# Order of the first loads, weight splits and products in a two-block transformer kernel

### Which function is being tuned?

```python
def rmsnorm(x, g):
    xf = x.astype(jnp.float32)
    y = xf * lax.rsqrt(jnp.mean(xf * xf, axis=-1, keepdims=True) + RMS_EPS)
    return (y * g.astype(jnp.float32)).astype(x.dtype)

def swiglu(x, w_gate, w_up, w_down):
    return (jax.nn.silu(x @ w_gate) * (x @ w_up)) @ w_down
...
        f = swiglu(rmsnorm(x, ffn1_pre_g[l]), ffn1_w_gate[l], ffn1_w_up[l], ffn1_w_down[l])
        x = x + 0.5 * rmsnorm(f, ffn1_post_g[l])
```

### What was edited?

The loads of x and of the first weight chunks alternate from the second block of x on. ScalarE and VectorE split the first two chunks directly behind the first and the second turned block, and the third before the third block is turned. The first half of the first chunk is computed as two quarters of 128 tokens, each waiting for its own block. The load of the mixer's constants moves behind the first conditioning sum.

```diff
--- before.py
+++ after.py
@@ -385,24 +385,32 @@
 
         i0 = at_i["chunk"]
         at_i["chunk"] += len(banks)
+
+        def part(c, t0, nt):
+            i, n, b, cols = i0 + c, plan[i0 + c][2], banks[c], slice(t0 * P, (t0 + nt) * P)
+            wh, wl = weight_part(m, "WH", i), weight_part(m, "WL", i)
+            w.wait_ge(*at("lo", i))
+            if t0 == 0:
+                clear(b)
+            for k in range(DK):
+                for tb in range(t0, t0 + nt):
+                    w.wait_ge(*at("H", r, tb, k // 4))
+                pe.matmul(PS[0:n, b, cols], wh[:, k, :], HH[:, k, cols], start=k == 0, stop=False)
+                pe.matmul(PS[0:n, b, cols], wh[:, k, :], HL[:, k, cols], start=False, stop=False)
+                ins = pe.matmul(PS[0:n, b, cols], wl[:, k, :], HH[:, k, cols], start=False, stop=k == DK - 1)
+                if t0 == 0 and r and c == 2 and k == 3:
+                    turn(r, 3)
+            if t0 + nt == 4:
+                ins.then_inc(*tick("pe", "mm", i))
+                free[b] = ("ev", i)
+
         for half in range(2):
-            for c, b in enumerate(banks):
-                i, n, cols = i0 + c, plan[i0 + c][2], slice(half * 256, half * 256 + 256)
-                wh, wl = weight_part(m, "WH", i), weight_part(m, "WL", i)
-                w.wait_ge(*at("lo", i))
-                if half == 0:
-                    clear(b)
-                for k in range(DK):
-                    w.wait_ge(*at("H", r, 2 * half, k // 4))
-                    w.wait_ge(*at("H", r, 2 * half + 1, k // 4))
-                    pe.matmul(PS[0:n, b, cols], wh[:, k, :], HH[:, k, cols], start=k == 0, stop=False)
-                    pe.matmul(PS[0:n, b, cols], wh[:, k, :], HL[:, k, cols], start=False, stop=False)
-                    ins = pe.matmul(PS[0:n, b, cols], wl[:, k, :], HH[:, k, cols], start=False, stop=k == DK - 1)
-                    if half == 0 and r and c == 2 and k == 3:
-                        turn(r, 3)
-                if half:
-                    ins.then_inc(*tick("pe", "mm", i))
-                    free[b] = ("ev", i)
+            for c in range(len(banks)):
+                if r == 0 and half == 0 and c == 0:
+                    part(c, 0, 1)
+                    part(c, 1, 1)
+                else:
+                    part(c, 2 * half, 2)
                 if half == 0 and c == 0:
                     turn(r, 2)
                 if half == 0 and r == 0 and c == 1:
@@ -1076,14 +1084,14 @@
     square_x(0, 1)
     w.wait_ge(*at("vec", 0))
     high_turned(0, 0)
+    highs(0)
     high_turned(0, 1)
-    highs(0)
+    highs(1)
     square_x(0, 2)
+    highs(2)
     high_turned(0, 2)
-    highs(1)
     square_x(0, 3)
     high_turned(0, 3)
-    highs(2)
     act(m["CA"][:, :], m["VT"][:, COL["c_2"]:COL["c_2"] + 8], ACT.Silu, "ca")
     ffn(0, 0)
 
@@ -1718,14 +1726,14 @@
     norm(0, 0)
     norm(0, 1)
     low_turned(0, 0)
+    lows(0)
     low_turned(0, 1)
-    lows(0)
+    lows(1)
     norm(0, 2)
+    lows(2)
     low_turned(0, 2)
-    lows(1)
     norm(0, 3)
     low_turned(0, 3)
-    lows(2)
 
     def later_vectors():
         c0, c1 = SIZES[1][0], sum(SIZES[3])
@@ -2326,10 +2334,11 @@
             row += n
     g.dma_start(m["IB"][:, :], A["mlstm_i_bias"].rearrange("a h -> h a")).then_inc(*tick("ib", n=16))
     g.dma_start(m["FB"][32:36, :], A["mlstm_f_bias"].rearrange("a h -> h a")).then_inc(*tick("ib", "ib", n=16))
+
+
+    ada_sums(0, 1)
     g.dma_start(m["C"][:, C_LOW:C_N], m["cst"][:, C_LOW:C_N]).then_inc(*tick("c2", "c2", n=16))
-
-
-    ada_sums(0, 5)
+    ada_sums(1, 5)
     w.wait_ge(*at("mm", MIX - 1))
     g.dma_start(m["CS1"][0:32, :], m["cs_tab"]).then_inc(*tick("cs", "cs", n=16))
     g.dma_start(m["FMT"][:, :], m["fm_tab"]).then_inc(*tick("fm", "fm", n=16))
@@ -2490,10 +2499,11 @@
     sp.dma_start(VS[8:16, 0, :], rows(A["c_2"])).then_inc(*tick("vs0", "vs", 0, n=16))
     sp.dma_start(m["X"][:, 1, :], A["x"][0, P:2 * P, :]).then_inc(*tick("x1", "x", 0, 1, n=16))
     load(0)
+    load(1)
     sp.dma_start(m["X"][:, 2, :], A["x"][0, 2 * P:3 * P, :]).then_inc(*tick("x2", "x", 0, 2, n=16))
-    load(1)
+    load(2)
     sp.dma_start(m["X"][:, 3, :], A["x"][0, 3 * P:4 * P, :]).then_inc(*tick("x3", "x", 0, 3, n=16))
-    for j in range(2, CHUNKS):
+    for j in range(3, CHUNKS):
         load(j)
         if j == F1 + 20:
             tiles(1)
```

### Where does the old version spend its time?

The page is one execution under the profiler, slowest core; times in us unless marked ns, Lnnn a source line. Parts: engine busy times, 40 slices in busy tenths (PEclk is TensorE's granted clock), DMA queues, the critical chain, the costliest instruction groups (busy, mean ns, idle before and its releaser), DMA issues.

```text
span 2786.8 us, 30690 instructions
## 1 busy us (share of the span) xinstructions
PE 2720.8 (98%) x12730; PEld 2190.0 (79%) x12730; DVE 1319.9 (47%) x1846; ACT 929.2 (33%) x1505; POOL 757.6 (27%) x627
## 2 busy tenths in 40 slices
PE   7999999999999999999999998999999999999999
PEld 6888886777777777888888765788888888888887
DVE  4343255555656544634434698463332454633323
ACT  4222233333444332432223433643222332332221
POOL 5574015544555476356700231000000000000000
PEclk9999999999999999999999997999999999999999
DMA  5454234333344255344543110023334323333332
GB/s 170 144 148 126 94 109 120 100 91 91 101 115 113 80 144 157 112 135 141 149 130 115 50 53 25 37 68 99 92 99 135 114 75 92 115 104 99 96 115 77
DMA packets 380763, 294.53 MB, mean 106 GB/s; under 512 B 14804, under 2 KB 334544, under 8 KB 380624
## 3 DMA queue, kind: packets, MB, share of 16 engines
q1 hardware_dynamic: 363632, 240.33, 29.3%
q0 software_dynamic: 16992, 52.25, 6.3%
HBM read 290.40 MB, written 2.13 MB: 105 GB/s over the span
## 4 chain that ended last, share of the span: by engine, by line
PE 86%; DVE 8%; ACT 3%; POOL 1%; DMA 1%; issue 1%; SPq 0%; DVEq 0%; ACTq 0%; POOLq 0%
PE PS L361 17%; PE PS L362 17%; PE PS L364 15%; PE PS L433 7%; PE PS L432 7%; PE PS L431 7%; PE PS L366 2%; PE PS L894 1%; PE PS L398 1%; PE PS L399 1%; PE PS L400 1%; PE PS L867 1%; DVE WL L1509 1%; PE PS L564 1%; DVE SCW L2112 1%; PE PS L589 1%
## 5 line engine op out<-in xcount | busy, mean ns | idle before, releaser
L361 PE MATMUL PS<-HH,WH 128*128 128x512 f32 x2248 | 905.8, 403 | 0.0
L362 PE MATMUL PS<-HL,WH 128*128 128x512 f32 x2248 | 878.1, 391 | 0.0
L364 PE MATMUL PS<-HH,WL 128*128 128x512 f32 x1967 | 769.3, 391 | 0.0
L1509 DVE TENSOR_TENSOR WL<-RAW,WH 128x1024 fp32r<-128x1024 f32 (+1 forms) x306 | 402.1, 1316 | 533.4 <-ACT WH L940 533.2
L361 PEld LDWEIGHTS PS<-HH,WH 128*128 128x128 f32 x2248 | 423.8, 189 | 129.0 <-issue 45.6
L362 PEld LDWEIGHTS PS<-HL,WH 128*128 128x128 f32 x2248 | 424.1, 189 | 90.5 <-issue 6.8
L940 ACT ACTIVATE WH<-RAW 128x1024 fp32r<-128x1024 f32 (+1 forms) x318 | 330.2, 1040 | 367.2 <-PE PS L366 303.1
L364 PEld LDWEIGHTS PS<-HH,WL 128*128 128x128 f32 x1967 | 370.8, 188 | 79.4
L2278 POOL TENSOR_SCALAR ADA<-ADA,CA 128x512 f32<-128x512 f32 x168 | 295.4, 1759 | 10.1 <-DMA ADA<-in_ada_w 2.7
L2275 POOL TENSOR_TENSOR ASUM<-ASUM,ADA 128x512 f32<-128x512 f32 x168 | 230.8, 1374 | 14.0
L431 PE MATMUL PS<-WHr,UH 128*128 128x512 f32 x576 | 224.1, 389 | 0.0
(11 more groups left out here) (335 smaller groups left out, 3361.3 us busy)
## 6 DMA issues: line engine op xcount, KB each, us to landing
ADA<-in_ada_w POOLq DMA_DIRECT2D x192, 256.0 KB, 3.2
RAW<-in_ffn_w_gate SPq DMA_DIRECT2D x88, 512.0 KB, 3.9
RAW<-in_ffn_w_up SPq DMA_DIRECT2D x88, 512.0 KB, 3.9
RAWD<-in_ffn_w_down SPq DMA_DIRECT2D x88, 512.0 KB, 3.5
RAW<-in_w_in SPq DMA_DIRECT2D x84, 512.0 KB, 3.9
RAW<-in_conv_w_in SPq DMA_DIRECT2D x24, 512.0 KB, 3.8
RAW<-in_attn_w_in SPq DMA_DIRECT2D x16, 512.0 KB, 3.8
RAW<-in_w_mlstm_branch SPq DMA_DIRECT2D x8, 512.0 KB, 4.1
```

Of the source, the lines that this page charges most:

```text
L361: pe.matmul(PS[:, b, :], wh[:, k, :], hi[:, k, :], start=k == 0, stop=False)
L362: pe.matmul(PS[:, b, :], wh[:, k, :], lo[:, k, :], start=False, stop=False)
L364: pe.matmul(PS[:, b, :], wl[:, k, :], hi[:, k, :], start=False, stop=False)
L1509: return v.tensor_tensor(out, x, y, op).then_inc(*tick("dve", *event))
```

### What were the times without the change?

| | |
|---|---|
| median of 3 runs | 2787.43 us (2785.80 to 2787.84) |
| profiled execution | 2788.58 us, span 2786.8 us |
| TensorE (PE) busy | 2720.8 us, 98% |
| VectorE (DVE) busy | 1319.9 us, 47% |
| ScalarE (ACT) busy | 929.2 us, 33% |
| GpSimd (POOL) busy | 757.6 us, 27% |
| mean granted clock of TensorE | 0.986 |
| chain of waits | PE 86%, DVE 8%, ACT 3% |

### What happened to the run time?

Run time stayed within half a per cent, down by 0.2%.

| | before | after |
|---|---|---|
| median, runs of both on one chip (11 each) | 2787.84 us | 2781.28 us |
| lowest to highest | 2785.80 to 2789.10 | 2778.24 to 2787.01 |
| ratio | | 0.998 (0.9972 to 0.9988) |
| span of the profiled execution | 2786.8 us | 2780.4 us |
| first product, full-width product | 16.04, 50.50 us | 14.93, 43.10 us |

A forecast was written before the change was run, and what follows sets the result against it. The prediction took the kernel as bound by TensorE (98% busy), with only the first 50 us affected. Its terms, 2.1 + 8.2 + 4.6 - 2.9 - 1.0 = 11.0 us, gave 2776.5 us, range 2772 to 2783.

The forecast's parts named there:

- the first product starts sooner: First weight chunk: ScalarE takes it amid its turned blocks, so TensorE's first product starts near 14.0 us, 2.1 us sooner.
- two waits of 4.12 us go: Second and third weight chunks: earlier splits and an earlier second load remove TensorE's two waits, 8.2 us together.
- two restarts: First 50 us: after each gap TensorE runs at the lower clock, costing some 2.3 us; about two go, 4.6 us.
- a wait before the fourth block is turned: Start-up on TensorE: about 1 us of waiting remains, as ScalarE squares the fourth block late; counted as -1.0 us.
- A narrow product (128 columns) costs as much as a wide one (256): First chunk's half: a 128-column instruction is taken as no cheaper than a 256-column one, since weights are loaded for each.
- 24 more, 2.9 us at the higher clock: First chunk's half becomes 48 instructions of 128 columns, 24 more than before, costing 2.9 us at the higher clock.
- the way to no gain: Start-up, 2785 us: 128-column products cost several times more, waits keep the clock low, the fourth block's chain eats the gain.
- Everything later shifts forward: After the first 50 us: all later work moves earlier; the mixer's constants are needed much later, GpSimd starts sums earlier.

### Why the forecast had the direction and missed the size

The forecast was 11.0 us; 6.6 us were measured by the medians (5.6 by the ratio), and 7.4 us within the first 50 us of the profiled execution. The 7.4 us in the forecast's own terms:

| term, us | forecast | measured |
|---|---|---|
| the first product starts sooner | 2.1 | 1.1 |
| two waits of 4.12 us go (measured with the turning beside them) | 8.2 | 7.9 |
| two restarts (stretches at the low clock after a wait) go | 4.6 | 3.5 |
| 48 narrow products in place of 24 wide ones | -2.9 | -5.1 |
| a wait before the fourth block is turned | -1.0 | 0 |
| sum | 11.0 | 7.4 |

**The main cause.** ScalarE used to split the second and third weight chunk only behind a block of tokens that TensorE had still to turn, so TensorE stood idle for 4.12 us before each. Splitting the chunks earlier in the engines' order removes both waits. With this change of order alone the kernel took 2776.63 us against 2787.24 (ratio 0.9961, 0.9948 to 0.9974), and the full-width products began at 36.90 instead of 50.50 us. The whole change reached only 43.10, because it also computes the first half of the first chunk as 48 narrow products. Narrow products alone made the kernel before 5.8 us slower (2792.99 us, ratio 1.002, 1.0011 to 1.003); taking them out of the changed kernel brought 2777.15 us (ratio 0.9964, 0.9951 to 0.9977) and the full-width products at 37.21, although the first product started at the same 14.9 us.

**Both waits go: right.** TensorE's waits for split weights fell from 12.0 us in three, two of them of 4.12 us, to 2.1 us in one.

**A narrow product (128 columns) costs as much as a wide one (256): right.** At the low clock both start 0.21 us apart, at the high one 0.11 (128 columns) and 0.12 us (256). The page "TensorE: Matmul & The Clock Gate" of the Trainium skill says, in its section "Back-to-back issue gap", that the spacing of a stream is set by the weight load and the product together. The near equality of 0.11 and 0.12 us fits that; it doesn't by itself show that the load is what fills the 0.11 us.

**"24 more, 2.9 us at the higher clock", and with it two restarts saved, 4.6 us: the step that failed.** The first half of the first chunk became 48 narrow products in place of 24 wide ones, and half of the 48 should have run at the high clock. All ran at the low one, 10.3 us instead of 5.2: 5.1 us lost in place of 2.9. The low clock then went on through the turning of the third block and into the second chunk, until about 28.3 us. With 24 wide products in their place the spacing fell to 0.12 us 4.5 us after the first one. So the second chunk's half still took 3.9 us in the changed kernel, against about 2.9 at the high clock, and turning the third block took 1.6 us, against 1.0 in the kernel before and 0.8 with the wide products. The narrow products thus cost 2.2 us more than forecast, and the restarts saved 1.1 us less. The forecast had named, as the way to no gain, narrow products several times dearer and waits that keep the clock low. Neither came: each cost as much as a wide one, and the clock stayed low with TensorE at work without a gap from 14.93 to 25.23 us. The same page, in "What's actually happening", says that "the default state is throttled, and activity releases the throttle". The 24 wide products agree (low at first, high from 19.46 us on); the 48 narrow ones don't, as 10.3 us of them without a gap left the clock low, and here the measurement decides. Why the narrow ones did not raise it, the runs don't show.

**The first product 2.1 us sooner: right in the mechanism, 1.1 us in the profiled execution.** By the forecast's own numbers (14.0 against 16.04 us) it was 2.0. The first block of x landed 5.7 us after its issue there, against 3.3 to 3.8 us in the kernel before and in all four variants. With the second half of the first chunk narrowed too, the program is the same up to this point; there x landed after 3.5 us and the product came at 13.47 us, 2.6 us sooner than before. What the narrow products buy is small: with wide ones the first product came at 14.91, only 1.4 us later than this 13.47, and 0.3 us of that is x landing later (3.8 us after its issue).

**A wait of 1.0 us before the fourth block is turned: absent in the changed kernel.** With wide products it is there (1.04 us); with narrow ones TensorE is so late that the block is ready. So the loss above was offset by 1.0 us, and that was luck: the forecast did not see it coming.

**Everything later shifts forward: nearly.** The lead of 7.4 us at 1640 us was 6.4 us at the end of the profiled execution. In the changed kernel with wide products and in the kernel before with the order alone, the lead was 13.3 and 13.6 us at the first full-width product, 12.5 and 11.9 us at the load that the kernel before issues at 1423 us, and 11.6 and 12.2 us at the end; the medians gained 10.1 and 10.6 us. In the changed kernel the lead changes in the sparse attention, where TensorE is busy for 30.5 of 40 us at a granted clock of 0.80 before and for 33.2 at 0.71 after (1680 to 1720 us). What takes these 1 to 3 us stays open.

### What carries over to other kernels?

Where TensorE waits for prepared operands, look first at what stands ahead of the preparation in its engine's program: moving three splits earlier on each of two engines was worth 10.6 us. New loads beside it added nothing that the times show (2777.15 us with them, 2776.63 without), and finer products took away. Don't narrow the products of a start-up to begin a little sooner: here it bought at most 1.4 us and the half chunk took 10.3 instead of 4.9 us. Judge a start-up change by when the steady part begins, which one trace gives to a few tenths, where single runs of one kernel lie up to 9 us apart. Check in a second trace when the first input landed, since that moved by 2.4 us here.

### What did the hardware show that I had not expected?

- A gapless stream of 48 products of 128 columns stayed at the lower of the two clock levels (1.2 GHz) for all of its 10.3 us, in three kernels. With 24 products of 256 columns in the same place the clock rose to the higher level (2.4 GHz) after 4.5 to 5.2 us, also in three. Where more work followed the narrow stream without a wait, the clock rose 3.1 and 4.2 us after its end, among products of 256 columns. Once the clock was high, 48 such narrow products over 5.3 us did not bring it down. What makes the difference the runs don't show.
- A product of 128 columns with its own weights is no cheaper than one of 256 at the low level (0.21 us both), and hardly at the high one (0.11 against 0.12 us).
- The same first load of x, issued at the same time, landed after 3.3 to 3.8 us in five profiled executions and after 5.7 us in one.
